# Whole block with routed experts on one core: a fifth ring place of 2 MB and a new order of places

## The chip, the cores and the metric

The kernel runs on one core of a Trainium2 chip. Times are device microseconds of one execution. The comparison is made on the median of several executions, and one further execution is recorded by the hardware profiler.

## The reference

256 tokens of width 1024 go through two blocks. The first block has a modulation vector, a mixer of two halves (retention, and a gated delta rule in chunks), and a feed-forward part with 32 experts, of which each token takes two. The second block has a pooling mixer and a gated feed-forward part with a convolution of width 3. Cut to what matters:

```
mod = silu(c) @ w_ada + b_ada                 # 1024 x 6144: 12 units of 2 MB
h = modulate(rmsnorm(x), shift1, scale1)
proj = h @ w_in                               # r_q r_k r_v r_g d_q d_k d_v d_z, 2 MB each, d_a d_b
ret = retention(rotary(r_q), rotary(r_k), r_v) -> rmsnorm * silu(r_g)
dn = gated_delta_rule(conv(d_q), conv(d_k), conv(d_v), ...) -> rmsnorm * silu(d_z)
x = x + gate1 * (concat(ret, dn) @ w_out)     # 4 MB
h2 = modulate(rmsnorm(x), shift2, scale2)
top group, top 2 experts of it; y = (silu(h2 @ w1[e]) * (h2 @ w3[e])) @ w2[e]   # 32 x 3 x 2 MB
x = rmsnorm(x + gate2 * y);  x = x + pool_mixer(rms_norm(x));  x = x + conv_ffn(rms_norm(x))
```

All data is 32 bit floating point. Weights are 289 MB in all, each read once.

## The kernel before

The five engines run five programs that are written out by hand and meet at semaphores. The order of the work on each engine is the order of its code. Nothing is planned at run time, apart from one branch for experts with more than 64 tokens.

Weights come through places of 2 MB (16 KB in each of 128 partitions). `slots` has four in `ring` (0 to 3) and three in `arena` (4 to 6). The arena holds the delta rule's own tensors after its first use, and becomes free for weights when `o1` has been computed. Place 3 (`HIGH`) holds the high halves of split projection weights in the first stage and becomes free after w_out.

`Slots.place(name, s)` gives each unit of weights a place, and remembers which unit was in that place before (`units.before`). All large loads are issued by SyncE in `sync_program`, strictly in order. `load` waits until the unit before in the same place has been used by TensorE (`used`), then issues the 2 MB. So a unit whose place is still taken holds up everything behind it in the code. For expert weights `load_halves` does the same by halves of 1 MB: the first half of a new unit may go out when TensorE has used the first half of the old one.

The order of the first stage on SyncE is: ada 0 to 3, dn 1, dn 0, dn 2, small loads, proj 2, 0, 1, ada 4, 5, 6, 7, proj 3, ada 10, 8, 9, proj 4, ada 11, wo 0, wo 1. Units `ada` are modulation columns, `dn` delta projections, `proj` the other projections in `w_in`, `wo` the output projection.

TensorE's program (`tensor_program`) interleaves them with the delta rule's triangular solve in six levels. `ada(j)` is 16 matmuls on unit j (line 549). `project(s)` is half a projection (24 matmuls, line 534); for it ScalarE makes the high part (`higher`, line 1958) and VectorE the low part (`lower`, line 1245) of the half unit. Line 620 is the `dn` projection. Level 5 holds `ada(7)`, the scores, and `ada(10)`; level 6 holds `project(6)` and `project(7)` (projection 3), then `ada(8)`. Projection 4 is `project(8)` and `project(9)`.

The experts follow in `tensor_experts`. In turn TensorE does up(i+1) (lines 1036 and 1039, 16 pairs of matmuls on w1 and w3), the turn of the hidden rows of i (line 1049), a gather for two more experts (line 1024, for every second expert), combine(i-1) (line 1076), and down(i) (lines 1060 and 1061, 8 pairs on w2). Weights of an expert are loaded in the order w1 and w3 of expert i+2 behind w2 of expert i. w2 of experts 0, 1 and 2 go to other rooms, outside the places.

The mixer's constants and the 17 units of the second feed-forward part (`fin`, `fout`) take the ring's places in the end.

Of the kernel before, what the change touches and what calls it, by code (L numbers as in the profile page):

```python
# [12 lines left out]
I32 = mybir.dt.int32  # L13
U32 = mybir.dt.uint32

R = 4
SLOTS = 64
HALF = 64
NBLK = 256 // SLOTS
# [81 lines left out]
def weights_after(i):  # L101

    if i == NE - 2:
        return (NE - 1,)
    return (i + 2,) if i + 2 < NE - 1 else ()
# [59 lines left out]
def program(nc, I, out):  # L166
    where, n_const = layout()
    ctx = ExitStack()
    with ctx:
        def sb(name, shape, dt=F32):  # L170
            return ctx.enter_context(nc.sbuf_tensor(name, shape, dt))

        def sem(name):
            return ctx.enter_context(nc.semaphore(name))
# [6 lines left out]
        with ExitStack() as room_w:  # L181
            ring = room_w.enter_context(nc.sbuf_tensor("ring", [128, R, 4096], F32))
        ring_r = sb("ring_r", [128, R, 4096], F32R)
        X = sb("X", [128, 2, 1024])
# [13 lines left out]
        def sa(name, shape):  # L198
            return room_a.enter_context(nc.sbuf_tensor(name, shape, F32))

        arena = sa("arena", [128, 3, 4096])
        proj = sa("proj", [128, 5, 2, 512])
# [198 lines left out]
        banks = Banks()  # L401
        slots = [ring[:, i, :] for i in range(R)] + [arena[:, i, :] for i in range(3)]
        slot_full = [sem(f"slot_full{s}") for s in range(R + 3)]
        half_full = [sem(f"half_full{s}") for s in range(R + 3)]
        units = Slots()
        HIGH = 3
        for name, s in ((("ada", 0), 0), (("ada", 1), 1), (("ada", 2), 2), (("ada", 3), HIGH), (("dn", 1), R + 1), (("dn", 0), R),
                        (("dn", 2), 0), (("proj", 2), 1), (("proj", 0), 2), (("proj", 1), 0), (("ada", 4), 1), (("ada", 5), 2),
                        (("ada", 6), 0), (("ada", 7), 1), (("proj", 3), 2), (("ada", 10), 0), (("ada", 8), 1), (("ada", 9), 0),
                        (("proj", 4), 2), (("ada", 11), 1), (("wo", 0), 0), (("wo", 1), 1)):  # L410
            units.place(name, s)
        units.inside[HIGH] = ("high",)
        phase_a = dict(units.count)
# [4 lines left out]
        def part_views(s):  # L418

            kind, i, half = parts[s]  # L420
            slot, cs = units.at[kind, i][0], slice(2048 * half, 2048 * half + 2048)
            high = ring_r[:, HIGH, 2048 * (s % 2):2048 * (s % 2) + 2048]
            return ring[:, slot, cs], high, ring_r[:, slot, cs]
# [5 lines left out]
            for k in weights_after(i):  # L429
                moe_order += [("w1", k), ("w3", k)]  # L430
        for i, name in enumerate(moe_order):
            units.place(name, (2, 4, 5, 6, 0, 1, 3)[i % 7])
        units.place(("mixer",), 0, 2)
        for i, name in enumerate([("fin", u) for u in range(11)] + [("fout", u) for u in range(6)]):
            units.place(name, (1, 3, 2, 0)[i % R], 2 if name[0] == "fin" else 1)

        first_a, first_b, second_in = sem("first_down_a"), sem("first_down_b"), sem("second_down")

# [1979 lines left out]
        def sync_program(sp):  # L2418
            def used(name):

                if name == ("high",):
                    return mm.of("wo", 1, 1)
                kind, i = name
                if kind == "ada":
                    return mm.of("ada", i)
                if kind == "dn":
                    return mm.of("dn", i, 3)
                if kind == "proj":
                    return mm.of("proj", i, 1)
                if kind == "wo":  # L2430
                    return mm.of("wo", 1, i)
                return mm.of("down" if kind == "w2" else "up", i)

            def used_half(name):
                kind = name[0]
                if kind in ("w1", "w3", "w2"):
                    return mm.of("down_half" if kind == "w2" else "up_half", name[1])
                return used(name)
# [82 lines left out]
            def expert(kind, e):  # L2521
                w, c = chunks[kind]
                return w[e].rearrange("(p c) n -> p c n", c=c)

            def load_halves(*names):
                for half in range(2):
                    for name in names:
                        s, _ = units.at[name]
                        src = expert(*name)
                        a, inner = src.shape[1] // 2, src.shape[2]  # L2530
                        dst = slots[s].rearrange("p (a b) -> p a b", b=inner)
                        old = units.before[name]
                        if old is None or old[0] == "dn":

                            sp.wait_ge(*mm.of("o1"))
                            sp.wait_ge(ret_rows, 2)
                        else:
                            sp.wait_ge(*(used(old) if half else used_half(old)))
                        if half:
                            sp.dma_start(dst[:, a:, :], src[:, a:, :]).then_inc(slot_full[s], 16)  # L2540
                        else:
                            sp.dma_start(dst[:, 0:a, :], src[:, 0:a, :]).then_inc(half_full[s], 16)
# [2 lines left out]
            load_halves(("w3", 0))  # L2545
            load_halves(("w1", 1), ("w3", 1))
            def load_rest(i):
                if i:
                    load_halves(("w2", i))
                for k in weights_after(i):  # L2550
                    load_halves(("w1", k), ("w3", k))

            load_rest(0)
            load_halves(("w1", 3))
            sp.wait_ge(*mm.of("wo", 1, 1))
            sp.dma_start(w2_first[2], w2_src[:, 2, :]).then_inc(first_b, 16)
# [11 lines left out]
            for i in range(3, MIDDLE - 1):  # L2568
                load_rest(i)
# [43 lines left out]
            for i in range(MIDDLE, NE):  # L2613
                load_rest(i)
# [62 lines left out]
        @block.sync  # L2677
        def _(eng):
            sync_program(eng)
# [26 lines left out]
```

## Time and profile before

| | us |
|---|---|
| median of 3 runs (935.22 to 938.39) | 935.26 |
| profiled execution | 936.65 |
| its span | 934.8 |
| TensorE busy | 902.3 (97%) |
| VectorE busy | 410.6 (44%) |
| ScalarE busy | 314.3 (34%) |
| GpSimd busy | 109.6 (12%) |

A busy time is the time in which an engine had an instruction at work. A stretch with TensorE busy all along can't be shortened by loading earlier. The line of granted clock shows full speed in nearly all slices. The profile's time for a transfer goes from the issue to the moment when the last of 16 DMA engines has finished it, so it includes the time that the transfer stood in the queue behind others.

### The profile page before, as it was taken

To read this page: it belongs to the slowest core of one execution; us is meant where nothing else is said; L and a number is where in the kernel's file an instruction comes from. 1 tells how busy PE (TensorE), PEld (TensorE's weight loads), DVE (VectorE), ACT (ScalarE), POOL (GpSimd) and SP (SyncE) were. 2 spreads that over 40 slices of the span, in tenths; PEclk is the share of its full clock that TensorE was granted. 3 is DMA by queue.
4 is the path that set the end of the run, shared out by engine and by line. 5 is a ranking of instruction groups with operands and counts; after the bars stand their busy time and mean duration, and the time that the engine had idled before them with its cause. 6 is when DMAs were issued, how large, how long until landed. Compare 5 with 4: busy or idle time off the path is not lost.

```text
span 934.8 us, 13443 instructions
## 1 busy us (share of the span) xinstructions
PE 902.3 (97%) x5533; PEld 581.5 (62%) x5533; DVE 410.6 (44%) x699; ACT 314.3 (34%) x507; POOL 109.6 (12%) x117
## 2 busy tenths in 40 slices
PE   5999998899999999999999999999999999999998
PEld 3688775577753444443444434444444899999886
DVE  2457624257622323222222322222323878888734
ACT  1227333244341223222232222222122555555531
POOL 1004753022100000000000000000000012222200
PEclk9999999899999999999999999999999999999999
DMA  9988229699799899999999999999999655555511
GB/s 339 301 175 222 90 91 348 209 296 419 303 391 376 336 421 420 420 421 420 421 419 417 421 421 420 421 420 420 421 421 378 207 181 180 181 181 181 182 43 46
DMA packets 85123, 289.38 MB, mean 310 GB/s; under 512 B 9283, under 2 KB 33339, under 8 KB 60863
## 3 DMA queue, kind: packets, MB, share of 16 engines
q1 hardware_dynamic: 82327, 284.04, 80.3%
q10 hardware_dynamic: 2728, 4.41, 1.3%
q8 instruction: 46, 0.75, 0.3%
q14 instruction: 22, 0.18, 0.1%
HBM read 287.38 MB, written 1.05 MB: 309 GB/s over the span
## 4 chain that ended last, share of the span: by engine, by line
PE 82%; DMA 8%; DVE 3%; POOL 2%; issue 2%; ACT 1%; SPq 1%; ACTq 0%; DVEq 0%; POOLq 0%
PE ps L1036 22%; PE ps L1060 11%; PE ps L534 7%; PE ps L1157 6%; PE ps L1158 6%; PE ps L1159 6%; PE ps L1024 6%; PE ps L620 4%; PE ps L1076 3%; DMA ring<-in_w_dram 3%; PE ps L1049 2%; DMA arena<-in_w_in_dram 2%; DMA ring<-in_w_ada_dram 1%; DMA ring<-in_w_in_dram 1%; PE ps L549 1%
## 5 line engine op out<-in xcount | busy, mean ns | idle before, releaser
L1036 PE MATMUL ps<-ring,proj 128*64 128x512 f32 x304 | 134.1, 593 | 0.0
L1039 PE MATMUL ps<-ring,proj 128*64 128x512 f32 x288 | 127.3, 594 | 0.7 <-DMA ring<-in_w_dram 0.7
L1039 PE MATMUL ps<-arena,proj 128*64 128x512 f32 x224 | 98.5, 593 | 0.0
L1860 DVE TENSOR_TENSOR w_l<-ring,w_h 128x2048 fp32r<-128x2048 f32 x33 | 75.5, 2291 | 44.8 <-ACT w_h L2212 44.8
L1157 PE MATMUL ps<-h_h,w_h 128*128 128x256 f32 x336 | 95.1, 283 | 0.0
L1158 PE MATMUL ps<-h_l,w_h 128*128 128x256 f32 x336 | 95.1, 283 | 0.0
L1159 PE MATMUL ps<-h_h,w_l 128*128 128x256 f32 x336 | 95.1, 283 | 0.0
L1036 PE MATMUL ps<-arena,proj 128*64 128x512 f32 x208 | 91.6, 593 | 0.0
L1716 DVE SCALAR_TENSOR_TENSOR RQ<-ps,gate_of,proj 128x512 f32<-128x512 f32 x32 | 24.0, 751 | 150.9 <-PE ps L1061 150.9
L1036 PEld LDWEIGHTS ps<-ring,proj 128*64 128x64 f32 x304 | 41.0, 137 | 79.2 <-issue 78.5
L2212 ACT CAST w_h<-ring 128x2048 fp32r<-128x2048 f32 x33 | 62.8, 1902 | 81.4 <-PE ps L1159 76.9
L2168 ACT CAST MX_r<-RQ 64x512 fp32r<-64x512 f32 x62 | 38.2, 616 | 145.8 <-DVE RQ L1716 145.1
L1704 DVE COPY proj<-ps 128x256 f32<-128x256 f32 x32 | 13.6, 424 | 132.8 <-PE ps L1049 132.8
L2160 ACT ACTIVATE proj<-ps 64x512 f32<-64x512 f32 x32 | 18.9, 590 | 155.8 <-PE ps L1039 155.8
L1024 PE MATMUL ps<-hT,proj 128*128 128x128 f32 x512 | 63.0, 283 | 2.6 <-DVE hT L1681 2.2
L1157 PEld LDWEIGHTS ps<-h_h,w_h 128*128 128x128 f32 x336 | 64.5, 192 | 0.0
L1158 PEld LDWEIGHTS ps<-h_l,w_h 128*128 128x128 f32 x336 | 64.5, 192 | 0.0
L1159 PEld LDWEIGHTS ps<-h_h,w_l 128*128 128x128 f32 x336 | 64.5, 192 | 0.0
L1036 PEld LDWEIGHTS ps<-arena,proj 128*64 128x64 f32 x208 | 28.2, 137 | 58.1 <-issue 58.1
L2149 ACT ACTIVATE proj<-ps,S 128x128 f32<-128x128 f32 x128 | 48.3, 458 | 44.8 <-PE ps L1024 44.8
L1024 PEld LDWEIGHTS ps<-hT,proj 128*128 128x128 f32 x512 | 60.0, 196 | 3.8 <-DVE hT L1681 2.3
L1060 PE MATMUL ps<-ring,proj 128*64 128x512 f32 x128 | 58.3, 598 | 0.6 <-issue 0.6
(381 smaller groups left out, 1635.2 us busy)
## 6 DMA issues: line engine op xcount, KB each, us to landing
ring<-in_w_dram SPq DMA_DIRECT2D x106, 1024.0 KB, 16.2
arena<-in_w_dram SPq DMA_DIRECT2D x80, 1024.0 KB, 16.1
ring<-in_w_ada_dram SPq DMA_DIRECT2D x11, 2048.0 KB, 11.2
ring<-in_ffn_w_in_dram SPq DMA_DIRECT2D x22, 1024.0 KB, 7.7
ring<-in_w_in_dram SPq DMA_DIRECT2D x6, 2048.0 KB, 16.2
ring<-in_ffn_w_out_dram SPq DMA_DIRECT2D x5, 2048.0 KB, 7.7
arena<-in_w_in_dram SPq DMA_DIRECT2D x2, 2048.0 KB, 21.5
ring<-in_w_out_dram SPq DMA_DIRECT2D x2, 2048.0 KB, 10.3
```

Of the source, the lines that this page charges most:

```text
L534: i = pe.matmul(ps[:, 0:512], rows_k, w[:, k, :], start=(first and k == 0), stop=(final and k == 3))
L1024: t = pe.matmul(ps[:, o:o + 128], XR[:, n, c * 128:(c + 1) * 128], pick[:, n, :, :].rearrange("p e s -> p (e s)"), start=(n == 0), stop=(n ...
L1036: pe.matmul(ps[0:SLOTS, :], XTe[i % 2][:, k, :], u1[:, k, :], start=(k == 0), stop=(k == 7))
L1039: t = pe.matmul(ps[64:64 + SLOTS, :], XTe[i % 2][:, k, :], u3[:, k, :], start=(k == 0), stop=(k == 7))
L1060: pe.matmul(ps[0:SLOTS, :], HTe[i % 2][:, k, :], w[:, 0:512], start=(k == 0), stop=(k == 3))
L1157: pe.matmul(ps, ah, bh, start=first, stop=False)
L1158: pe.matmul(ps, ah, bl, start=False, stop=False)
L1159: return pe.matmul(ps, al, bh, start=False, stop=final)
L1860: ve.tensor_tensor(low, src, dst.bitcast(F32), ALU.subtract).then_inc(split_ready, 1)
L2149: i = ac.activation(XT2[:, :, c, :], PS[b][:, 128 * (c % 4):128 * (c % 4) + 128].rearrange("p (e s) -> p e s", e=2), ACT.Identity, scale=m ...
L2168: ac.copy(YB[i % 2][own, j, :], YG[own, :]).then_inc(E.high_rows, 1)
L2212: ac.copy(dst, src).then_inc(w_high, 1)
```

## The change

There are five places in the ring, eight in all; the arena's are now 5, 6 and 7. [...] Units take places in another order, in the first stage, in the experts and in the second feed-forward part. The order in which SyncE issues the units is the same, but for how w1 and w3 of expert 2 and w1 of expert 3 are written down.

```diff
-R = 4
+R = 5
-        HIGH = 3
+        HIGH, FIFTH = 3, 4
         for name, s in ((("ada", 0), 0), (("ada", 1), 1), (("ada", 2), 2), (("ada", 3), HIGH), (("dn", 1), R + 1), (("dn", 0), R),
-                        (("dn", 2), 0), (("proj", 2), 1), (("proj", 0), 2), (("proj", 1), 0), (("ada", 4), 1), (("ada", 5), 2),
-                        (("ada", 6), 0), (("ada", 7), 1), (("proj", 3), 2), (("ada", 10), 0), (("ada", 8), 1), (("ada", 9), 0),
-                        (("proj", 4), 2), (("ada", 11), 1), (("wo", 0), 0), (("wo", 1), 1)):
+                        (("dn", 2), FIFTH), (("proj", 2), 0), (("proj", 0), 1), (("proj", 1), 2), (("ada", 4), FIFTH), (("ada", 5), 0),
+                        (("ada", 6), 1), (("ada", 7), FIFTH), (("proj", 3), 2), (("ada", 10), 0), (("ada", 8), 1), (("ada", 9), FIFTH),
+                        (("proj", 4), 0), (("ada", 11), 2), (("wo", 0), 1), (("wo", 1), FIFTH)):
...
-            units.place(name, (2, 4, 5, 6, 0, 1, 3)[i % 7])
-        units.place(("mixer",), 0, 2)
+            units.place(name, (2, 0, 5, 6, 7, 1, FIFTH, HIGH)[i % (R + 3)])
+        units.place(("mixer",), 1, 2)
...
-            units.place(name, (1, 3, 2, 0)[i % R], 2 if name[0] == "fin" else 1)
+            units.place(name, (FIFTH, HIGH, 2, 0, 1)[i % R], 2 if name[0] == "fin" else 1)
...
-                if i:
-                    load_halves(("w2", i))
+                load_halves(("w2", i))
...
-            load_rest(0)
+            load_halves(("w1", 2))
+            load_halves(("w3", 2))
             load_halves(("w1", 3))
...
-    nc = _bacc.Bacc("TRN2", target_bir_lowering=False, num_devices=1)
+    nc = _bacc.Bacc("TRN2", target_bir_lowering=False, num_devices=1, dynamic_dma_scratch_size=256)
```

## Rows read from the trace of the kernel before

**Rows 1.** The page: span, moved GB/s in 40 slices, the large queue.
```profile
span 934.8 us, 13443 instructions
...
GB/s 339 301 175 222 90 91 348 209 296 419 303 391 376 336 421 420 420 421 420 421 419 417 421 421 420 421 420 420 421 421 378 207 181 180 181 181 181 182 43 46
...
q1 hardware_dynamic: 82327, 284.04, 80.3%
```

**Rows 2.** TensorE in order of time: start, us, line, operation, count [idle before, releaser].
```profile
154.79 1.93 PE L549 MATMUL ps<-ring,S 128*32 128x512 f32 x16 [1.04 <-DMA ring<-in_w_ada_dram]
...
161.15 0.38 PE L694 MATMUL ps<-RQ 128*128 128x128 f32 x2
166.42 3.64 PE L549 MATMUL ps<-ring,S 128*32 128x512 f32 x16 [4.88 <-DMA ring<-in_w_ada_dram]
...
185.55 1.92 PE L549 MATMUL ps<-ring,S 128*32 128x512 f32 x16
...
197.88 2.06 PE L534 MATMUL ps<-ring_r,vrow_r 128*128 128x512 f32 x8 [0.26 <-ACT ring_r L1958]
```

**Rows 3.** Windows: length, busy per engine (instructions), granted clock, DMA share, GB/s.
```profile
150.00:175.00 25.00, 19.08 (x184) 11.93 (x183) 9.74 (x18) 10.11 (x12) 0.00 (x0) 0.86 0.96 342
...
300.00:325.00 25.00, 25.00 (x134) 11.71 (x130) 6.33 (x10) 5.83 (x13) 1.99 (x2) 1.00 0.85 340
```

**Rows 4.** SyncE in order of time, first stage: from first issue to last, and count.
```profile
62.23 20.61 SPq L2446 DMA_DIRECT2D ring<-in_w_in_dram  x3
99.56 41.52 SPq L2446 DMA_DIRECT2D ring<-in_w_ada_dram  x4
...
152.74 17.74 SPq L2446 DMA_DIRECT2D ring<-in_w_ada_dram  x3
183.90 0.55 SPq L2446 DMA_DIRECT2D ring<-in_w_in_dram  x1
```

**Rows 5.** TensorE in order of time, late experts: turns of the hidden rows.
```profile
661.34 0.69 PE L1049 MATMUL ps<-consts,proj 64*128 64x64 f32 x4
...
675.29 0.69 PE L1049 MATMUL ps<-consts,proj 64*128 64x64 f32 x4
```

**Rows 6.** The chain that ended last, 600 to 745: start, us, what.
```profile
633.44 0.62 PE ps L1049 x4
...
645.68 25.99 DMA ring<-in_w_dram
...
702.48 0.57 PE ps L1036
703.06 0.42 PE ps L1036
...
710.22 0.70 issue
```

**Rows 7.** TensorE in order of time: last use of dn 2, and ada 5.
```profile
75.19 7.07 PE L620 MATMUL ps<-hT,ring 128*128 128x256 f32 x32
...
142.00 1.92 PE L549 MATMUL ps<-ring,S 128*32 128x512 f32 x16
```

**Rows 8.** DMA issues near 99.6, 183.9 and 684.9: count, KB each, us to landing.
```profile
ring<-in_w_ada_dram SPq DMA_DIRECT2D x1, 2048.0 KB, 7.9
...
ring<-in_w_in_dram SPq DMA_DIRECT2D x1, 2048.0 KB, 11.9
...
arena<-in_w_dram SPq DMA_DIRECT2D x2, 1024.0 KB, 26.5
```

**Rows 9.** VectorE in order of time: the split of projection 3.
```profile
162.82 4.49 DVE L1245 TENSOR_TENSOR ring_r<-ring,ring_r 128x2048 fp32r<-128x2048 f32 x2
```

**Rows 10.** SyncE in order of time, the experts: issues that follow a release.
```profile
281.86 0.33 SPq L2564 DMA_DIRECT2D consts<-in_w_dram  x1
...
314.98 0.33 SPq L2542 DMA_DIRECT2D arena<-in_w_dram  x1
...
684.88 2.13 SPq L2540 DMA_DIRECT2D arena<-in_w_dram  x1
```

## The prediction

> **What bounds the kernel now.** I read the page first, then TensorE in order of time, then the transfers' queue, then both together at the end of the experts.
>
> On the page the GB/s line shows two kinds of stretch: from slice 15 to slice 30 the transfers run at 420 GB/s without a break, and in slices 3 to 9 they fall as low as 90 [rows 1]. TensorE's busy time lies near 97% throughout, so a place of 2 MB more can only be worth the few idle pieces of TensorE that end with a transfer. There are two places where that is so.
>
> The first is the delta and retention part, 100 to 250 us. TensorE is idle for 1.04 us before a modulation unit at 154.79, then for 4.88 us before the next at 166.42, and that next unit takes 3.64 us for 16 matmuls where the one at 185.55 takes 1.92 [rows 2]. [...] Behind it comes a piece of 0.26 us before the last projection at 197.88 [rows 2]. The queue's own record tells why: unit ada 10 was issued only at 152.74 and projection 4 only at 183.90, each as soon as the place that it takes had been used, and not because the DMA engines were full [rows 4].
>
> The second is the end of the experts. Up to about 645 an "up" and a "down" take TensorE 12.2 us between turns of the hidden rows (633.44 to 645.68); from 661.34 to 675.29 the same stretch takes 13.95 us, and the chain of waits goes there through a 26 us old transfer [rows 5, 6]. The last "up" runs from 702.48 to 710.22, 7.74 us, where a first pair of 0.57 us and 15 at 0.42 make 6.9 [rows 5, 6]. So the queue is late by 1.75 and 0.84 us there. An expert costs 6 MB, 6 x 2.49 = 14.96 us at 420 GB/s, and TensorE needs 14.0: the transfers lose about 1 us of lead with every expert, and the lead is just used up at the end.
>
> **The change, part by part.**
>
> 1. Places of the first stage. Old: three places (0, 1, 2) carry dn 2, the projections, ada 4 to 11 and w_out. New: four (0, 1, 2, 4), and no entry of the SP queue that loads 2 MB is added or lost. What moves is the entry's release. Old: projection 1 takes dn 2's place, so that the three issues from 62.23 end only at 82.8, when the last dn matmuls are done (82.26) [rows 4, 7]. New: projections 2, 0 and 1 take the places of ada 0, 1 and 2, used before 26 us, and are issued together; ada 4 waits for dn 2 and goes out at 82.3 instead of 99.56 [rows 4]. Every later unit moves up by one user:
> - ada 5 waits for projection 2, ada 6 for projection 0, ada 7 for ada 4, projection 3 for projection 1 (140.1). With ada 7 out at 133.2 and landed 7.9 us later [rows 8], projection 3, a strided load that takes up to 11.9 us from an idle queue [rows 8], lands by 152.
> - ada 10 waits for ada 5, whose matmuls end at 143.9 [rows 7]: issued 144.0 instead of 152.74. It stands behind projection 3. 2 MB at the 342 GB/s of this stretch take 6.1 us [rows 3], so it lands by 158; TensorE wants it at 160.4 (161.5 less the 1.04). Both idle pieces go: 1.04 + 4.88 = 5.92 us.
> - The slow clock at 166.42 stood behind the idle time, and the unit at 185.55 shows its price at full clock: 3.64 - 1.92 = 1.72 us. I count it whole. The bounds are 0 (the clock is low there for another reason) and 1.72.
> - Projection 4 waits for ada 10, used by 162.4: issued 21 us sooner, landed by 174.3, 4.2 us of splitting behind it, wanted at 190. 0.26 us go.
> - ada 8, 9, 11 and w_out are issued 4 to 19 us earlier; none is waited for now, so nothing is gained.
> Sum of the first stage: 5.92 + 1.72 + 0.26 = 7.9 us.
>
> The new waits stand on SP alone. Behind ada 11, which now waits for projection 3's matmuls (176), are queued w_out and the first expert weights; they want ada 8 (180) and ada 11 (199), later ones, so the wait blocks nobody. What the order relies on is that ScalarE and VectorE can split projection 3 earlier. VectorE does that in the 4.49 us from 162.82 on, right behind the masks of the scores [rows 9]; its work ahead shifts by 1.04 us, so the first half is there at 164.1, while TensorE, with ada 10 (1.9) and 16 small matmuls (1.3) behind 160.4, gets to the low part of projection 3 at 163.7 + 1.9 = 165.6. Hidden by 1.5 us; without that cover up to 4.5 us would come back.
>
> 2. Expert weights in eight places. w1, w3 and w2 of experts 3 to 31 take the same number of transfers. w1 of expert 2 goes to a free place and is issued with the arena's units, about 24 us before the release that it waits for now. At the start of the experts SP then stands again, before w2 of expert 2, until the first half of down 0 (281.86, in the new kernel 281.9 - 7.9 = 274.0) [rows 10]. From that issue on both kernels have the same 168 MB before them (w2 of 2, w2 of 3 to 31, w1 and w3 of 5 to 31). Old: last issue 684.88, landed 26.5 us later, 711.4 [rows 8, 10]: 429.5 us for 168 x 2.494 = 419 us of transfer. Of the other 10.5 us, 4.8 are a dry queue: 340 GB/s in the window 300 to 325 are (1 - 340/420) x 25 [rows 3], with SP held until 314.98 [rows 10]. With eight places the same release (up 4) serves a unit that is two further on in the order, 4 MB stand in the queue meanwhile (10 us), and the 4.8 us are gone. New last landing: 274.0 + 429.5 - 4.8 = 698.7, which is 12.7 us earlier. TensorE asks for 7.9 + 1.75 + 0.84 = 10.5 us earlier. So both waits at the end go, 2.6 us, with 2.2 us of lead to spare. Bounds: 0 and 2.6. Value taken: 2.6.
>
> 3. Mixer and feed-forward. The mixer's constants and the first feed-forward units are issued some microseconds earlier, their readers come well behind them, and no wait for a transfer stands there now: 0. 
>
> What is late next, when the stalls go: the 2.0 us of GpSimd before 115 and the short ScalarE and VectorE pieces after 215, which all move with TensorE.
>
> Sum: 7.9 + 2.6 = 10.5 us. The profiled execution took 936.65 us (span 934.8 and 1.85 around it), so 926.1 for a like one; against the median of 935.26, which is the one that is compared, 924.8.
>
> [...]
>
> **Rivals.**
> - Half of it: the first stage's gain holds in part. Either the splits of projection 3 or another in-order piece on VectorE (up to 4.5 us), or the lead at the end doesn't last (2.6). 935.26 - 5.9 = 929.4 with the former, 927.4 with the latter. For it: VectorE's margin is 1.5 us and the lead's 2.2 us. Against it: both are positive. 927 to 930.6.
> - No change: the transfers' end doesn't move, and what TensorE wins early it waits for late. With the last landing at 711.4 as now, nothing of 10.5 is kept: 935. Against it: that end is the sum of bytes and of dry time, and 17 us of releases come earlier at 99.56 alone [rows 4]. That the fifth place stands idle because SP is held in order at an earlier wait gives the same time; my walk through the entries finds no such wait before w2 of expert 2.
> - Slower: the transfers need the scratch after all, and from 274 on they run at less than 420 GB/s. The margin of 2.2 us is used up at a rate 0.5% lower; at 12.7/419 = 3.0% lower the kernel is as before; at 5% lower it loses 21 us against 12.7: 935.3 + 8.2 = 943.5. [...]
>
> **How the numbers follow.** Likeliest (0.66): 924.8, its own range 923 to 927. Half (0.20): 927 to 930.6. No change (0.07): 933 to 936. Slower (0.07): 937.6 to 944. The low end of the range is 10.5 + 0.5 (part 3) and about 1 us for small pieces below 935.26; the high end takes in the half cases: 923 to 930.5 leaves out 0.14 and an edge. What a measurement of this kernel can tell from no change is about 0.5%, 4.7 us, so faster means below 930.6: 0.86; within: 0.07; slower: 0.07.
>
> **What would show it.** Right: ada 4 issued near 82, ada 10 near 144; no wait of L549 for a transfer after 100 us (the two at the start stay), no 3.64 us unit behind 100; experts' first pair of "up" some 8 us earlier; no dry window near 300; the turns of the hidden rows 12.2 us apart up to the end; last weights landed near 699. Wrong: another engine's name in the idle piece before projection 3; a rate below 420 GB/s between 325 and 690; a chain that still goes through a 26 us old transfer at the end.

## The result, and the profile after

| | before | after |
|---|---|---|
| median, us | 935.37 (935.22 to 938.39, 4 runs) | 923.28 (922.34 to 924.04, 4 runs) |
| profiled execution, us | 936.65 | 922.34 |
| its span, us | 934.8 | 920.5 |
| TensorE busy, us | 902.3 | 894.2 |
| mean granted clock in it | 0.993 | 1.0 |

The ratio is 0.9863 with the interval 0.9846 to 0.9881: 12.1 us by the medians, and 922.4 us when the ratio is put on the 935.26 of before. The forecast was 924.8, with 923.0 as the low end. Direction and places were right; the gain is larger than the sum, by 1.6 to 2.4 us, and lies outside the forecast's range. One execution of a kernel below (`e8_ada10_own_place`) took 1138.77 us at a mean granted clock of 0.754 and is left out of its median.

The page after, with the lines that answer to those of before [rows 1]:

```profile
span 920.5 us, 13443 instructions
...
GB/s 337 306 174 256 163 175 323 295 333 308 396 275 422 420 420 420 420 420 420 419 420 418 420 421 420 424 419 420 421 421 357 209 188 184 184 182 183 134 1 47
...
q1 hardware_dynamic: 82327, 284.04, 81.4%
```

The number of instructions and the megabytes of the queue are the same. The 90 and 91 of slices 5 and 6 are 163 and 175 now, the 336 of slice 14 is gone, and the 420 GB/s start two slices earlier (13 instead of 15) and end in the same slice.

TensorE after, in order of time, the pieces that answer to [rows 2]:

```profile
151.97 1.92 PE L549 MATMUL ps<-ring,S 128*32 128x512 f32 x16
...
158.65 1.92 PE L549 MATMUL ps<-ring,S 128*32 128x512 f32 x16
...
187.71 2.99 PE L534 MATMUL ps<-ring_r,vrow_r 128*128 128x512 f32 x12
```

No bracket is left in them: ada 7 (151.97), ada 10 (158.65) and projection 4 (187.71) start with no idle time before them, and ada 10 takes 1.92 us where it took 3.64.

Four windows after; the columns are those of [rows 3]:

```profile
100.00:125.00 25.00, 22.87 (x293) 19.42 (x289) 14.29 (x19) 12.39 (x16) 18.82 (x26) 1.00 0.32 105
150.00:175.00 25.00, 25.00 (x238) 18.06 (x230) 9.86 (x18) 10.04 (x12) 0.00 (x0) 1.00 0.88 315
250.00:275.00 25.00, 25.00 (x138) 11.54 (x136) 6.89 (x20) 7.71 (x16) 0.00 (x0) 1.00 0.74 287
300.00:325.00 25.00, 25.00 (x134) 11.70 (x131) 7.81 (x15) 6.66 (x14) 1.42 (x2) 1.00 1.02 422
```

TensorE is busy in the whole window from 150 (19.08 us before), and 300 to 325 moves at 422 GB/s instead of 340: the dry piece is gone. Two windows of before that the prediction made no use of belong beside these:

```profile
100.00:125.00 25.00, 22.75 (x274) 19.20 (x271) 12.76 (x15) 11.38 (x16) 17.25 (x24) 0.93 0.27 86
250.00:275.00 25.00, 24.14 (x127) 13.71 (x125) 8.77 (x46) 7.00 (x15) 0.46 (x2) 0.93 0.99 391
```

The granted clock is 0.93 in both. In windows of 1 us it reads 0.50 from 116 to 119 and from 256 to 259, as it does from 165 to 170, so the profiled execution of before had a low clock in a piece of each, and not only in the window from 150. After, all four windows read 1.00.

SyncE after, from first issue to last, against [rows 4] and [rows 10], and the last issues' time to landing, against [rows 8]:

```profile
82.25 49.70 SPq L2446 DMA_DIRECT2D ring<-in_w_ada_dram  x4
138.37 0.55 SPq L2446 DMA_DIRECT2D ring<-in_w_in_dram  x1
142.27 12.05 SPq L2446 DMA_DIRECT2D ring<-in_w_ada_dram  x3
160.63 0.55 SPq L2446 DMA_DIRECT2D ring<-in_w_in_dram  x1
...
668.03 2.13 SPq L2540 DMA_DIRECT2D arena<-in_w_dram  x1
```

```profile
arena<-in_w_dram SPq DMA_DIRECT2D x2, 1024.0 KB, 26.6
```

Ada 4 goes out at 82.25 (forecast 82.3), ada 10 at 142.27 (144.0), projection 4 at 160.63, the last expert weights at 668.03. They take 26.6 us to land, so they are there at 694.6 (698.7 forecast).

The turns of the hidden rows after; the pair answers to [rows 5]:

```profile
649.15 0.69 PE L1049 MATMUL ps<-consts,proj 64*128 64x64 f32 x4
...
661.35 0.69 PE L1049 MATMUL ps<-consts,proj 64*128 64x64 f32 x4
```

They are 12.20 us apart, where the same pair was 13.95. The 26 us old transfer of [rows 6] has no successor: the list of TensorE's waits after names transfers only in the first 60 us (the columns: wait, us in total, times, longest).

```profile
PE ps L549 <- DMA ring<-in_w_ada_dram: 4.7, 2, 4.2
PE ps L1024 <- DVE hT L1681: 2.2, 1, 2.2
PE ps L517 <- POOL arena L2314: 1.9, 1, 1.9
```

The shift of each matmul's start against before, added up along the profiled pair, gives the account:

| piece | forecast | in the pair |
|---|---|---|
| low clock near 116 (window 100 to 125) | not counted | 1.6 |
| ada 7's wait | 1.04 | 1.1 |
| ada 10's wait | 4.88 | 4.95 |
| low clock in ada 10, and just behind it | 1.72 | 1.9 |
| projection 4 | 0.26 | 0.93 |
| low clock at the first gather (window 250 to 275) | not counted | 1.6 |
| end of the experts, two waits | 2.6 | 2.5 |
| mixer and feed-forward | 0 | 0 |
| sum | 10.5 | 14.6 (spans: 14.3) |

The two lines of clock outside ada 10 are not in every execution: the pair differs by 14.3 us, the medians by 12.1. The profiled run of before is 1.3 us above its median and that of after 0.9 below.

### The profile page after: what moved, and what is told of

It is laid out like the page before. It is cut to its first block, busy times and chain, and to the rows that moved or that the text cites. A ratio compares the mean times of both kernels' runs of the same rounds, so it can differ in the third digit from the quotient of the medians.

```text
span 920.5 us, 13443 instructions
## 1 busy us (share of the span) xinstructions
PE 894.2 (97%) x5533; PEld 575.6 (63%) x5533; DVE 410.8 (45%) x699; ACT 314.4 (34%) x507; POOL 108.5 (12%) x117
## 4 chain that ended last, share of the span: by engine, by line
PE 88%; DVE 3%; DMA 3%; POOL 2%; issue 2%; ACT 1%; SPq 1%; ACTq 0%; DVEq 0%; POOLq 0%
PE ps L1036 24%; PE ps L1060 12%; PE ps L534 7%; PE ps L1024 7%; PE ps L1159 7%; PE ps L1158 7%; PE ps L1157 7%; PE ps L620 4%; PE ps L1076 3%; PE ps L1049 2%; DMA arena<-in_w_in_dram 2%; PE ps L549 2%; PE ps L517 1%; PE ps L508 1%; PE ps L1141 1%
## 5 line engine op out<-in xcount | busy, mean ns | idle before, releaser
L1039 PE MATMUL ps<-ring,proj 128*64 128x512 f32 x320 | 140.9, 593 | 0.0
L1036 PE MATMUL ps<-ring,proj 128*64 128x512 f32 x304 | 133.9, 593 | 0.0
L1036 PE MATMUL ps<-arena,proj 128*64 128x512 f32 x208 | 91.6, 593 | 0.0
L1039 PE MATMUL ps<-arena,proj 128*64 128x512 f32 x192 | 84.6, 593 | 0.0
L1060 PE MATMUL ps<-ring,proj 128*64 128x512 f32 x144 | 65.6, 598 | 0.6 <-issue 0.6
L1061 PE MATMUL ps<-ring,proj 128*64 128x512 f32 x144 | 65.6, 598 | 0.0
```

Of the source, the lines that this page charges most:

```text
L1036: pe.matmul(ps[0:SLOTS, :], XTe[i % 2][:, k, :], u1[:, k, :], start=(k == 0), stop=(k == 7))
L1039: t = pe.matmul(ps[64:64 + SLOTS, :], XTe[i % 2][:, k, :], u3[:, k, :], start=(k == 0), stop=(k == 7))
L1060: pe.matmul(ps[0:SLOTS, :], HTe[i % 2][:, k, :], w[:, 0:512], start=(k == 0), stop=(k == 3))
L1061: t = pe.matmul(ps[64:64 + SLOTS, :], HTe[i % 2][:, k, :], w[:, 512:1024], start=(k == 0), stop=(k == 3))
```

## The experiments

The theory behind them: the fifth place pays in two separate places, about 9 us in the first stage and 2.6 at the end of the experts, and an unused fifth place by itself pays nothing. The first rivals were that either place alone gives everything, or that the compile option `dynamic_dma_scratch_size=256` does something of its own. No kernel leaves out any part of the work.

**Each half alone, and the room alone** (one chip; before: 935.96, 933.47 to 937.35, 21 runs).

`e1_first_stage`: the first stage's new places; the experts keep seven places and a four-place end.

```
-            units.place(name, (2, 0, 5, 6, 7, 1, FIFTH, HIGH)[i % (R + 3)])
+            units.place(name, (0, 5, 6, 7, 1, FIFTH, HIGH)[i % 7])
...
-            units.place(name, (FIFTH, HIGH, 2, 0, 1)[i % R], ...)
+            units.place(name, (FIFTH, HIGH, 0, 1)[i % 4], ...)
```

> The first stage has the changed kernel's four places; the experts keep their seven, with the releases that they had before (ring place 2 stays empty). Theory: the two parts add up, since the experts' transfers all move with the release that starts them. Then this one wins the first stage's part alone: 935.3 - 7.9 = 927.4 by the terms of the prediction, or about 926 if the slow clock of TensorE costs more than counted; both late waits at the end of the experts (1.75 and 0.84 us) stay. Rival: the last transfer's landing does not move without the eighth place, and the end of the experts eats what the first stage wins: 933 to 935.

Measured: 926.92 (926.29 to 927.22), ratio 0.9901 [0.9886, 0.9917], so 9.0 us. At the end of its experts both late transfers are still there. First two turns of the hidden rows, then the list of TensorE's waits:

```profile
650.78 0.69 PE L1049 MATMUL ps<-consts,proj 64*128 64x64 f32 x4
664.88 0.69 PE L1049 MATMUL ps<-consts,proj 64*128 64x64 f32 x4
```

```profile
PE ps L1039 <- DMA ring<-in_w_dram: 0.8, 1, 0.8
```

The turns are 14.10 us apart instead of 12.20; the 0.8 us in the list lie between them, at 661.30. The last "up" shows no idle time, but takes 7.69 us (691.99 to 699.68) where the same matmuls of the changed kernel take 7.02 (688.46 to 695.48). What TensorE won in the first stage is kept, and the two waits at the end stay as they were.

`e2_experts`: three places in the first stage as before, eight for the experts.

```
+            units.place(name, (2, 5, 6, 7, 4, 0, 1, 3)[i % 8])
...
+            units.place(name, (1, 3, 2, 4, 0)[i % R], ...)
```

> The first stage keeps its three places; the experts have eight. Theory: only the waits of the last two experts go, 2.6 us: 932.7, with the 4.9 us wait before ada 10 and its slow 16 matmuls as before. Rival (the eighth place is also worth something to the middle of the experts, or nothing at all because the queue is released in order): 930 or less, or 935.

Measured: 934.88 (933.62 to 936.18, 11 runs), ratio 0.9988 [0.9978, 0.9997], so 1.1 us (0.3 to 2.1). Its trace has the turns at full pace,

```profile
661.94 0.69 PE L1049 MATMUL ps<-consts,proj 64*128 64x64 f32 x4
674.14 0.69 PE L1049 MATMUL ps<-consts,proj 64*128 64x64 f32 x4
```

12.20 us apart, and no wait of L1039 for a transfer. Matmul for matmul 2.45 us are won there against the profiled run of before: 1.75 between the turns and 0.70 in the last "up". The profiled run also had a low clock elsewhere, in the middle of the experts (0.93):

```profile
500.00:525.00 25.00, 22.72 (x114) 12.08 (x112) 5.46 (x11) 5.43 (x12) 0.00 (x0) 0.93 1.01 419
```

So the mechanism is shown by the trace; of its size the medians show only about half. One reason can be seen in the trace of `e8_ada10_own_place` (below), whose experts have seven places. It also had a low clock near 503, which cost 1.74 us, and then its turns are 12.59 us apart instead of 13.95:

```profile
659.84 0.69 PE L1049 MATMUL ps<-consts,proj 64*128 64x64 f32 x4
672.43 0.69 PE L1049 MATMUL ps<-consts,proj 64*128 64x64 f32 x4
```

TensorE came to the late transfers later and had less to wait for: 0.39 and 0.71 us were left of the 2.45. The profiled run of `e10_fill_before_ada10_sized` shows the same (a low clock near 501, turns 12.53 us apart). So with seven places the waits at the end take back most of such a loss, and with eight there is nothing that could. That lowers what the eighth place wins in these executions; how often it happens the medians do not tell.

`e3_room_only`: five places and the compile option, the fifth never used; every unit keeps the place that it had.

```
-R = 4
+R = 5
...
+            units.place(name, (2, 5, 6, 7, 0, 1, 3)[i % 7])
...
+    nc = _bacc.Bacc("TRN2", ..., dynamic_dma_scratch_size=256)
```

> [...] Theory: nothing changes, 935.3 within 0.7 us, transfers in the experts at 420 GB/s. Rival: the room itself or the moved addresses are worth something; the 1.6 us that the prediction fell short of would be here: 933.7 (or slower, if transfers needed the scratch: rate below 420 GB/s).

Measured: 934.9 (933.55 to 937.56, 11 runs), ratio 0.9995 [0.9984, 1.0006]. The row of moved data in it:

```profile
GB/s 339 303 178 219 91 94 372 194 291 418 305 408 391 332 419 420 421 421 419 420 421 417 421 421 420 422 419 419 421 421 374 191 181 180 181 181 185 187 36 46
```

417 to 422 GB/s in slices 15 to 30, in the experts, as before [rows 1]. The option and the unused place cost nothing and bring nothing that the medians can tell; the rival of slower transfers is out.

`e0_changed_again`: the changed kernel beside them.

> The changed kernel once more, on the same chip as its parts. Theory (the surplus over the forecast is TensorE's clock, which falls after short idle pieces in some executions only): 922.3 to 924, and the time of each execution follows its mean granted clock, about 1.7 us for 0.3% of clock. Rival (the surplus is work that always goes): all executions the same within 0.3 us.

Measured: 923.22 (922.32 to 926.02), ratio 0.9866 [0.9849, 0.9883]. Its four runs and their mean clocks are 922.32 (1.0), 922.38 (1.0), 924.07 (0.998), 926.02 (0.996). The gains of the halves, 9.0 and 1.1, add up to 10.1 of 12.7 us; with the 2.45 of e2's trace it is 11.5. That the time follows the mean clock bears out the theory on record for this run, but it says nothing yet of whether the kernel before loses more by it.

**Why ada 10 was late, and what the low clock costs** (one chip; before: 935.64, 933.71 to 938.56, 23 runs). I had said that ada 10 was issued late because of its place and not because the DMA engines were full. The rival is that the engines were full.

`e8_ada10_own_place`: e3 with ada 10 in the unused fifth place, and nothing else moved.

```
-(("ada", 10), 0)
+(("ada", 10), 4)
```

> The kernel before with the fifth place given to ada 10 alone, which so waits for no release and is issued right behind projection 3 at 144 instead of 152.7; the experts keep seven places. Theory of the prediction (the wait for ada 10 is set by the release of its place): it lands some 8 us sooner, 4.9 + 1.9 us are won, 929.2. Rival (seen since in the landings of before: from 140 on each 2 MB lands 5.4 to 6.2 us behind the one before, the queue was full, and what was late is the batch of ada 6, ada 7 and projection 3 released together at 140): ada 10 still lands at 166 and nothing is won, 935 to 936.

Measured: 935.83 (933.84 to 938.33, 11 runs), ratio 1.0004 [0.9991, 1.0016]. SyncE issues and the time of ada 10 from issue to landing, then TensorE:

```profile
142.20 0.76 SPq L2446 DMA_DIRECT2D ring<-in_w_in_dram  x1
143.00 17.87 SPq L2446 DMA_DIRECT2D ring<-in_w_ada_dram  x3
```

```profile
ring<-in_w_ada_dram SPq DMA_DIRECT2D x1, 2048.0 KB, 21.3
```

```profile
164.44 3.64 PE L549 MATMUL ps<-ring,S 128*32 128x512 f32 x16 [4.55 <-DMA ring<-in_w_ada_dram]
```

The kernel to compare with is e3, from which it differs in this place alone, and whose profiled run has no low clock before 160 either. There ada 10 is issued at 151.19 and takes 13.5 us, so it lands at 164.7, and the wait is 4.85 us. Here it is issued 8.2 us earlier (143.00), takes 21.3 us, lands at 164.3, and the wait is 4.55 us still. All but 0.4 of the 8.2 us were spent in the queue. My statement was wrong: its own release was not what held ada 10 back.

`e4_fill_before_ada10`: the kernel before, with matmuls on constants ahead of ada 10, to keep TensorE at work through the wait.

```
                         scores(h)
+                    turn_over(17)
                     ada(10)
```

> The kernel before, with 17 matmuls on constants in front of ada 10 (0.28 us each, 4.8 us), which fill the wait for its weights and do nothing else. The 4.9 us stay, only TensorE is busy in them. Theory (idle time lowers the clock, and that is what made the 16 matmuls take 3.64 us): ada 10 takes 1.92 us and what follows no longer runs slow, 1.9 us are won, 934.1 against 936.0. Rival (the clock is low there for another reason): 936.0, and 3.64 us again.

Measured: 935.71 (933.95 to 939.44, 12 runs), ratio 0.9998 [0.9983, 1.0012]. The filler, and ada 10 behind it:

```profile
159.82 7.50 PE L503 MATMUL ps<-consts 128*128 128x256 f32 x34
167.26 1.92 PE L549 MATMUL ps<-ring,S 128*32 128x512 f32 x16
```

I had counted 0.28 us for each call of `turn_over`; each is two records and takes 0.44. So 7.5 us of work stood in a wait of 4.9, and the overrun ate the 1.7 us that ada 10 won (1.92 instead of 3.64). It decides nothing about the time; a smaller filler follows below.

`e5_fill_short_wait` and `e7_fill_two_waits`: the changed kernel with filler in the 1.94 us wait for GpSimd near 113 (and in a second one).

```
                 L2 = LT[level % 2]
+                if level == 2:
+                    turn_over(7)
```

> The changed kernel with 7 matmuls on constants in the 1.9 us wait for GpSimd before 115. Theory (the falls of the clock for 3.4 us behind that wait, in some executions, are what spreads the times from 922.3 to 926.0): all executions at 922.3 to 922.7, median 922.4, mean clock 0.999 to 1.0. [...]

> As the one before, and 2 matmuls more in front of the first gather of the experts, where the kernel before showed a second fall of the clock at 256. Theory: as good as the one before or better by what falls there are (0 to 0.8 us in the median): 922.2 to 922.6, a version that beats both kernels by being steady. Rival: the fillers delay what stands behind them by 0.3 us or more: 923.5.

Measured: 925.1 (923.81 to 925.65), ratio 0.988 [0.9861, 0.9898], and 924.23 (923.72 to 926.35), ratio 0.9878 [0.9858, 0.9898]. Both are misses, in part because the filler took 3.18 us in a wait of 1.94 and pushed the solve back by 1.2 us. With this wait filled the runs of e5 still spread over 1.8 us, and its profiled run shows a low clock (0.93) in the window 475 to 500.

**The batch, and fillers of the right size** (one chip; before: 936.06, 935.08 to 937.73, 12 runs). After e8 the theory was: what was late is the whole batch of ada 6, ada 7 and projection 3, which in the kernel before goes out within 4 us,

```profile
140.09 0.99 SPq L2446 DMA_DIRECT2D ring<-in_w_ada_dram  x2
143.98 0.70 SPq L2446 DMA_DIRECT2D ring<-in_w_in_dram  x1
```

right behind the slices at 90 GB/s [rows 1]. Ada 10 waits behind these 6 MB. The root is projection 1, which stands in dn 2's place and holds up ada 4 and all behind it.

`e12_proj1_own_place`: e3 with projection 1 in the fifth place, and ada 10 left where it was.

```
-(("proj", 1), 0)
+(("proj", 1), 4)
```

> The kernel before with the fifth place given to projection 1 alone; experts in seven places. Ada 10 is still released by ada 6's matmuls at about 152, but ada 6 no longer waits for projection 1 and goes out at 123.7 behind ada 5, so that two 2 MB loads fewer stand in the queue between 140 and 160. Theory (what was late is the batch released at 140): ada 10 lands near 161, wait before it 1 us or less, no slow clock behind it, no wait before ada 7: 7 us won, 929 to 930. Rival (the release of ada 10's own place sets the wait): 935 to 936.

Measured: 928.74 (927.05 to 930.83), ratio 0.9915 [0.9901, 0.993], so 8.0 us with no other place changed in its favour. The issues of ada 6 to 9 and projection 3, ada 10's time to landing, and TensorE:

```profile
143.73 0.55 SPq L2446 DMA_DIRECT2D ring<-in_w_in_dram  x1
152.49 10.45 SPq L2446 DMA_DIRECT2D ring<-in_w_ada_dram  x3
```

```profile
ring<-in_w_ada_dram SPq DMA_DIRECT2D x1, 2048.0 KB, 8.0
```

```profile
160.59 1.92 PE L549 MATMUL ps<-ring,S 128*32 128x512 f32 x16 [0.42 <-DMA ring<-in_w_ada_dram]
...
190.31 2.06 PE L534 MATMUL ps<-ring_r,vrow_r 128*128 128x512 f32 x8 [0.41 <-ACT ring_r L1958]
```

Ada 10 is issued as late as before (152.49 against 152.74), but takes 8.0 us to land instead of 13.5, because ada 6 and ada 7 had been issued by 133.4. Projection 3 went out as before (143.73) and landed after 10.0 us instead of 16.9, at 153.7. Ada 10's wait is 0.42 us instead of 4.88. Together with e8 this settles the cause: an early issue into a full queue gave 0.3 us of wait back, a late issue into a nearly empty one 4.5. By the rows 1.1 + 4.5 + 1.9 = 7.5 of the 8.0 us are accounted for. Projection 4's stall is still there (0.41), since in this kernel it keeps its old place; the changed kernel releases it 16 us sooner.

`e10_fill_before_ada10_sized`: as e4, with `turn_over(11)`.

> The kernel before with 11 matmuls on constants in front of ada 10. The kernel with 17 showed 0.44 us for each instead of 0.28, so that its filler was 7.5 us in a wait of 4.9 and gave back half of what the clock won. 11 are 4.9 us. Theory: ada 10 and what stands behind it at full clock, 1.7 to 1.9 us won, 934 against 935.8, mean clock 0.998 or more. Rival: no gain, 935.8.

```profile
159.92 4.91 PE L503 MATMUL ps<-consts 128*128 128x256 f32 x22
164.76 1.92 PE L549 MATMUL ps<-ring,S 128*32 128x512 f32 x16
```

Measured: 933.12 (931.47 to 933.91), ratio 0.9965 [0.9953, 0.9977]: 2.9 us by the medians (2.2 to 4.4 by the interval) for keeping TensorE at work while it waits for the same transfer, of which the row of ada 10 gives 1.7. Its six runs have a mean clock of 0.998 to 1.0, and its profiled one (931.73) reads 1.00 in the windows 100 to 125, 150 to 175 and 250 to 275, which were 0.93, 0.86 and 0.93 before, but 0.93 in 500 to 525. The term of 1.72 us is real. The rest would be falls elsewhere, of which these six runs had fewer; nothing in the edit explains that, and it may be chance.

`e9_fill_short_wait_sized`: the changed kernel with `turn_over(4)` in the short wait.

> The changed kernel with 4 matmuls on constants (1.8 us) in the 1.9 us wait for GpSimd before 115; 7 were 3.1 us and delayed the solve by 1.2. Theory (the clock falls behind this wait in some executions): 922.3 to 922.7, median 922.4. Rival (falls come elsewhere too): median 923 or more, with falls of the clock at other idle pieces such as the branch in the middle of the experts.

Measured: 922.73 (922.33 to 923.49), ratio 0.9856 [0.9842, 0.9871]; the filler takes 1.89 us. Its profiled run shows no low clock from 100 to 900. Against the changed kernel the median is not told apart (923.22 and 923.28). Its four runs lie within 1.2 us, where the four of e0 spread over 3.7 and the four of the result over 1.7; e5, with the same wait filled, spread over 1.8. That the filler makes the kernel steadier is not shown.

`e11_ada4_in_wait`: the changed kernel with real work in that wait. Ada 4 is moved from the end of level 2 to its start, on TensorE and on ScalarE.

```
                 L2 = LT[level % 2]
+                if level == 2:
+                    ada(4)
...
                 elif level == 2:
                     project(4)
-                    ada(4)
```

> The changed kernel with ada 4 moved from behind project(4) into the wait for GpSimd before 115, on TensorE and ScalarE. It lands at 99.6 now and can run there. Theory: its 1.86 us fill the 1.9 us wait with work that has to be done anyway: 1.9 us won and no fall of the clock at 115, 920.5 to 921.5. Rival: without ada 4 behind project(4) the next level of the solve waits for VectorE in its stead and the gain is given back: 923.

```profile
113.17 1.92 PE L549 MATMUL ps<-ring,S 128*32 128x512 f32 x16
115.18 1.15 PE L517 MATMUL ps<-arena 64*64 64x64 f32 x32
```

Measured: 921.88 (920.58 to 923.2), ratio 0.9844 [0.9832, 0.9857]. The wait of 1.94 us for GpSimd is filled with 1.92 us of work that was to be done anyway: ada 4 went out at 82.25 and took 17.3 us to land, so it is there at 99.6. From before the wait to behind the place that ada 4 left, the matmuls of its profiled run gain 1.9 us on those of the changed kernel, so the rival (the gain is given back at the next level) is out. The fastest run, 920.58, is 1.7 us below the fastest of the changed kernel (922.32). It is the best kernel of the study by its median, though the intervals of the two ratios overlap.

## Where the prediction was right, and which step failed

**Where the time goes.** Right. e1 gives 9.0 us for the first stage and e2's trace 2.45 for the end of the experts; e3 gives zero for the unused place and the option.

**The two waits of the modulation units.** 1.04 + 4.88 was forecast, 1.1 + 4.95 measured. The result of this step was right and one sentence of it wrong: "not because the DMA engines were full" (e8, e12). I read the late issue of ada 10 off SyncE and did not look at how long it took from there. The DMA share of 0.96 in the window [rows 3] already said that the engines were full. The number came out right, in part by luck, because the forecast walked the whole order, in which ada 6, ada 7 and projection 3 move too.

**Low clock in ada 10.** 1.72 forecast, 1.9 measured, e10 in accord. The window from 150 reads 0.86 [rows 3]. The fall came in every profiled run that had the long wait unfilled: ada 10 took 3.64 us in the profiled runs of before [rows 2], e2, e3 and e8, and 1.92 in e4 and e10 with filler and in e12 and after without a long wait. Behind the short waits it came in some runs and not in others, as the table below shows.

**Projection 4: the step that failed.** "0.26 us go" was forecast. Against the changed kernel, from start to start, the stall costs 0.93 in the profiled run of before, 0.93 to 1.11 in five others whose projection 4 keeps its old place (e2, e4, e8, e10, e12) and 1.90 in e3. The stall in [rows 2] is one of two; the second stood on the very next row of TensorE,

```profile
200.11 1.20 PE L534 MATMUL ps<-ring_r,vrow_r 128*128 128x512 f32 x4 [0.17 <-DVE ring_r L1245]
```

and both are shown too small. From start to start the two cost 0.51 and 0.45 us, some 0.25 more than the brackets say. The matmuls of L534 overlap: from 171 to 183 sixteen of 399 ns each are busy for 4.1 us, so an idle piece in brackets begins where the last of them ends and not where the next could have started. In e3, whose places are those of before, the row reads

```profile
197.25 3.44 PE L534 MATMUL ps<-ring_r,vrow_r 128*128 128x512 f32 x12 [1.21 <-ACT ring_r L1958]
```

TensorE came to it 1.6 us earlier than in before, while projection 4 landed only 0.6 us earlier (182.33 + 12.9 against 183.90 + 11.9). The profiled run of e3 has no low clock but ada 10's, like that of the changed kernel, and its last matmul starts 12.5 us later. So here the waits and ada 10's clock alone are worth nearly all of it: ada 7's wait, ada 10's, its low clock, projection 4 and the end of the experts are 1.10 + 4.92 + 1.93 + 1.90 + 2.49 = 12.3 us. In the pair of the account the same terms are 11.4. The sum had 10.5 for them; projection 4 is 0.7 us of the difference in the pair and 1.6 in e3.

**Low clock elsewhere: put at nothing, and what it adds stays open.** This is the other term that the sum lacks. The one behind ada 10's wait, 0.86 in the window from 150 [rows 3], was the only low clock that the prediction used. Windows of 25 us show two more pieces of 1.6 us each in the profiled execution of before, behind a wait of 2.0 us for GpSimd (window 100 to 125) and at the first gather (250 to 275), where the row of after takes less:

```profile
254.62 5.44 PE L1024 MATMUL ps<-hT,proj 128*128 128x128 f32 x32 [0.45 <-issue]
```

```profile
244.04 3.81 PE L1024 MATMUL ps<-hT,proj 128*128 128x128 f32 x32 [0.45 <-issue]
```

They make up 3.2 of the pair's 14.6 us. But such falls come and go, and the changed kernel has them too. The lowest granted clock of the 25 us windows in each stretch of the profiled runs ("filled" where the wait at that place was filled with matmuls):

| run | 100 to 125 | ada 10 | 225 to 275 | 475 to 525 |
|---|---|---|---|---|
| before | 0.93 | 0.86 | 0.93 | 1.00 |
| e2 | 0.93 | 0.86 | 1.00 | 0.93 |
| e3 | 1.00 | 0.86 | 1.00 | 1.00 |
| e8 | 1.00 | 0.86 | 1.00 | 0.93 |
| e4 | 1.00 | filled, 1.00 | 0.93 | 1.00 |
| e10 | 1.00 | filled, 1.00 | 1.00 | 0.93 |
| e12 | 0.93 | 1.00 | 0.96 and 0.97 | 1.00 |
| e1 | 0.93 | 1.00 | 1.00 | 1.00 |
| after | 1.00 | 1.00 | 1.00 | 1.00 |
| e0 | 0.93 | 1.00 | 1.00 | 1.00 |
| e11 | filled, 1.00 | 1.00 | 0.93 | 1.00 |
| e5, e7 | filled, 1.00 | 1.00 | 1.00 | 0.93 |
| e9 | filled, 1.00 | 1.00 | 1.00 | 1.00 |

Without ada 10's column the six runs with the first stage of before (before to e10) have seven falls, the three with the new one and no filler (e1, after, e0) have two. An estimate from all executions: the mean clock of the 56 of before that ran beside the experiments is 0.9942, that of the eight of the changed kernel 0.9984. Ada 10's fall alone takes 0.14 x 25 of 935 us, 0.0037. The 0.0005 that is left is a quarter of a short fall (0.07 x 25 us), some 0.4 us. The mean clock of those eight goes from 0.996 to 1.0, so this can't be told from nothing. The spread of the changed kernel, 922.3 to 926.0 us at mean clocks of 1.0 to 0.996, follows these falls. The fastest runs on one chip, 933.47 and 922.32, differ by 11.15 us.

So the 12.1 us of the medians, 11.1 to 14.4 by the interval, are met by the terms of the sum at their measured size, 11.4 to 12.3. What falls elsewhere add to that stays open, and with it how far the surplus over the forecast goes beyond projection 4.

**End of the experts.** 2.6 forecast, 2.45 in the pair and in e2's trace. The last landing came 4.1 us before the forecast 698.7. TensorE, which releases the places, ran 12.2 us early there instead of the 7.9 that the forecast took.

**Split of projection 3, mixer and feed-forward, scratch.** VectorE was not late (in the changed kernel it starts the split at 159.88, and TensorE takes the first half from 161.57 on with no idle time), the last stage gave nothing, the compile option for the scratch nothing (e3: 934.9 us, ratio 0.9995, 417 to 422 GB/s). That an option with this name could be costed at 0 by the kind of the queue was my estimate. What it does for the fifth place no run shows: all kernels with five places (e2, e3, e8, e12 and the changed kernel with its variants) are compiled with it. Rivals half, no change and slower are out.

## What to carry to other kernels

When a transfer is late, read three times for it: when it was issued, what was issued before it and had not landed, and when it landed; a place given to the late one alone moved the first by 8.2 us and the last by 0.4 (e8). Count a low clock in every window of the profiled run, and before it is called a gain look for it in several runs of both kernels: a pair of executions shows what differs, not what differs always. Price a stall from start to start and not by its idle time (0.51 us where the bracket says 0.26). A long wait on the engine that bounds can be worth filling even with work that isn't needed (2.9 us in e10), but size the filler by a row of the same instruction, since one too long gives the gain back (e4, 7.5 us in a wait of 4.9: 935.71 against 935.64) or loses (e5, 3.2 in 1.9: 925.1 against 923.28).

## What the runs showed of the hardware

- The fall of TensorE's clock, to 0.50 in windows of 1 us, also came behind short waits, in some executions: near 116 us behind 2.0 us of waiting, and in the middle of the experts (window 500 to 525 of e2, 0.93) where TensorE stood 2.28 us for VectorE ahead of a gather. Each cost 1.4 to 1.75 us in the profiled pairs. Of the ten profiled runs that had the first wait unfilled five show it, and of all fourteen five show the second. Behind the wait of 4.55 to 5.0 us before ada 10 it came in all four profiled runs that had it unfilled, and cost 1.9 to 2.1.
- A 2 MB load issued 8.2 us earlier behind 6 MB that had not landed took 21.3 us instead of 13.5 and landed 0.4 us earlier (e8 against e3); issued late, with the load before it 1.2 us from its end, it took 8.0 us (e12).
- 22 records of a matmul of 128x256 in 32 bit floating point on constants took 4.91 us in e10, 0.22 us each, and every call in the program makes two of them.
- Compiled with `dynamic_dma_scratch_size=256`, the kernels moved 417 to 422 GB/s (e3, slices 15 to 30) and 418 to 424 GB/s (after, slices 13 to 30) through the experts, where before moved 417 to 421 (slices 15 to 30) without the option.
